# The last twelve loads of a weight stream, each issued only when the load two in front of it has landed

## What was changed

SyncE gets one more wait in front of each of the last twelve tiles of the stream: until the tile two in front has landed. The wait for the free ring slot stays. Order, sizes and destinations of all loads are unchanged.

```diff
 LAST_PARTS = 2
+NEAR_END = 12
+IN_FLIGHT = 2
 WHOLE = ("out", 3, 3)
...
 
                     last = STREAM[n - RAW]
                     sp.wait_ge(mod_made if last[0] == "mod" else w_used, last[1] + 1)
+                if n >= len(STREAM) - NEAR_END:
+
+                    wait_landed(sp, STREAM[n - IN_FLIGHT])
                 if tile == ("mod", 3 * NK - 1):
                     for i in range(LAST_PARTS):
                         sp.dma_start(raw[:, n % RAW, part_cols(i)], w_stream[:, n, part_cols(i)]
```

## The computation

```python
def _layer(x, c, w_ada, b_ada, w_in, w_pool_grp, pool_scale, sinks, w_pool_up, w_attn_up, w_out, ln_g, ln_b):
    mod = jax.nn.silu(c) @ w_ada + b_ada
    shift, scale, gate = jnp.split(mod, 3, axis=-1)
    u = x * (1 + scale[:, None, :]) + shift[:, None, :]
    h = u @ w_in
    p_in, p_gate, q, k, v, a_gate, g_merge = jnp.split(
        h, [OFF_PGATE, OFF_Q, OFF_K, OFF_V, OFF_AGATE, OFF_MERGE], axis=-1)
    y_pool = _pool_mixer(p_in, w_pool_grp, pool_scale) * jax.nn.silu(p_gate)
    y_attn = _sliding_window_attention(q, k, v, sinks) * jax.nn.silu(a_gate)
    g_pool, g_attn = jnp.split(jax.nn.sigmoid(g_merge), N_BRANCHES, axis=-1)
    merged = g_pool * (y_pool @ w_pool_up) + g_attn * (y_attn @ w_attn_up)
    out = merged @ w_out
    return _layernorm(DEEPNORM_ALPHA * x + gate[:, None, :] * out, ln_g, ln_b)
```

## Baseline

| what | before |
|---|---|
| median time, three runs | 501.21 us |
| time of the profiled execution | 500.1 us |
| its span on the slowest core (7) | 498.3 us |
| spans of the eight cores | 494.7 to 498.3 us |
| PE busy | 404.8 us (81%) |
| DVE (VectorE) busy | 336.3 us (67%) |
| ACT (ScalarE) busy | 189.9 us (38%) |
| DMA traffic | 160.21 MB, mean 322 GB/s |
| share of `raw<-w_stream` DMA in the chain of waits that ended last | 49% |

### One profiled run, no edit

The page is one execution under the profiler, slowest core; times in us unless marked ns, Lnnn a source line. Parts: engine busy times, 40 slices in busy tenths (PEclk is TensorE's granted clock), DMA queues, the critical chain, the costliest instruction groups (busy, mean ns, idle before and its releaser), DMA issues.

```text
span 498.3 us, 4205 instructions; the slowest of 8 cores (494.7 to 498.3 us)
## 1 busy us (share of the span) xinstructions
PE 404.8 (81%) x1640; PEld 265.0 (53%) x1640; DVE 336.3 (67%) x322; ACT 189.9 (38%) x192; POOL 0.2 (0%) x4
## 2 busy tenths in 40 slices
PE   4887974786878579875989899987999889999950
PEld 4832321232323224654767678875788567776630
DVE  0446266444626641875988899788777889988986
ACT  2600000000000003553676664545776566675500
POOL 0000000000000000000000000000000000000000
PEclk9987989798889888998899999999899989999985
DMA  8999999999999999999999999999999999999952
GB/s 218 294 337 329 344 339 338 339 314 341 335 339 343 330 337 327 340 324 343 337 336 343 326 344 335 329 337 334 339 335 341 310 343 336 339 341 341 337 178 84
DMA packets 23347, 160.21 MB, mean 322 GB/s; under 512 B 2848, under 2 KB 2976, under 8 KB 4384
## 3 DMA queue, kind: packets, MB, share of 16 engines
q1 hardware_dynamic: 22464, 157.42, 93.8%
q10 hardware_dynamic: 864, 2.53, 2.0%
HBM read 158.89 MB, written 1.05 MB: 321 GB/s over the span
## 4 chain that ended last, share of the span: by engine, by line
DMA 49%; PE 27%; DVE 13%; ACT 6%; issue 3%; ACTq 1%; DVEq 0%; SPq 0%
DMA raw<-w_stream 49%; PE ps L760 6%; DVE lo L487 5%; PE ps L714 5%; PE ps L709 4%; PE ps L710 4%; ACT hi L327 4%; DVE raw L464 3%; PE ps L772 3%; PE ps L722 2%; DVE arena L537 1%; ACT arena L385 1%; PE ps L762 1%; PE ps L765 1%; PE ps L840 1%
## 5 line engine op out<-in xcount | busy, mean ns | idle before, releaser
L487 DVE TENSOR_TENSOR lo<-raw,hi 128x2048 fp32r<-128x2048 f32 x75 | 171.4, 2289 | 54.5 <-ACT hi L327 54.3
L327 ACT CAST hi<-raw 128x2048 fp32r<-128x2048 f32 x75 | 143.0, 1909 | 104.8 <-DMA raw<-w_stream 104.7
L464 DVE CUSTOM_DVE_ANT_0 raw<-raw,c,columns_sb 128x2048 f32<-128x2048 f32 x47 | 110.3, 2347 | 89.9 <-DMA raw<-w_stream 83.2
L760 PE MATMUL ps<-raw,x_in 128*128 128x512 f32 x128 | 78.5, 771 | 43.4 <-DMA raw<-w_stream 35.6
L709 PE MATMUL ps<-hi,u_own 128*128 128x512 f32 x236 | 97.1, 412 | 13.9 <-ACT hi L327 13.7
L710 PE MATMUL ps<-hi,u_own 128*128 128x512 f32 x236 | 94.0, 398 | 0.0
L760 PEld LDWEIGHTS ps<-raw,x_in 128*128 128x128 f32 x128 | 29.8, 244 | 85.7 <-DMA raw<-w_stream 51.1
L714 PE MATMUL ps<-lo,u_own 128*128 128x512 f32 x236 | 66.5, 403 | 5.8 <-DVE lo L487 5.2
L709 PEld LDWEIGHTS ps<-hi,u_own 128*128 128x128 f32 x236 | 45.4, 192 | 28.4 <-ACT hi L327 12.6
L714 PEld LDWEIGHTS ps<-lo,u_own 128*128 128x128 f32 x236 | 42.5, 189 | 24.1 <-DVE lo L487 16.3
L348 ACT CAST u_own<-x_in 128x128 fp32r<-128x128 f32 x16 | 4.8, 298 | 130.6 <-DVE x_in L504 130.6
(11 more groups left out here) (98 smaller groups left out, 238.6 us busy)
## 6 DMA issues: line engine op xcount, KB each, us to landing
raw<-w_stream SPq DMA_DIRECT2D x147, 1024.0 KB, 19.3
x_in<-xt ACTq DMA_DIRECT2D x4, 512.0 KB, 10.6
arena<-w_grp SPq DMA_DIRECT2D x1, 1024.0 KB, 19.2
raw<-w_stream SPq DMA_DIRECT2D x2, 512.0 KB, 18.3
out<-z SPq DMA_DIRECT2D x4, 256.0 KB, 3.2
early<-consts ACTq DMA_DIRECT2D x1, 416.0 KB, 22.5
ident<-identity SPq DMA_DIRECT2D x1, 64.0 KB, 5.4
columns_sb<-cols SPq DMA_DIRECT2D x1, 52.0 KB, 3.7
```

The source lines that it names most:

```text
L327: nc.scalar.copy(hi[:, m % HI], raw[:, slot(("w", m))]).then_inc(w_hi, 1)
L464: nc.vector.tensor_tensor_reduce(out=tile, in0=tile, in1=c2[:], scale=0.5, scalar=bias[:, n:n + 1], op0=ALU.mult, op1=ALU.add, accum_out=m ...
L487: nc.vector.tensor_tensor(lo[:, s], raw[:, s], hi[:, m % HI].bitcast(F32), ALU.subtract).then_inc(w_lo, 1)
L760: nc.tensor.matmul(ps[:, bank], u_full[:, k, T:], raw[:, s, n * NB:(n + 1) * NB], start=k == 0, stop=k == NK - 1)
```

## Timing with the edit

The edit cost 0.9% of the run time.

The change made the kernel slower: 505.04 us (median of five runs, 504.63 to 507.20) against 501.16 us (five runs, 500.43 to 501.63), a ratio of 1.009 with a 95% interval of 1.007 to 1.011, or 3.9 us. Measured a second time on another chip it was 1.0076 (1.0056 to 1.0097). The profiled execution of the changed kernel took 504.63 us, its span is 502.9 us on the slowest core (1); the eight spans are 498.1 to 502.9 us.

A forecast was written before the change was run, and what follows sets the result against it. The prediction took the stream of loads through the DMA engines as the bound. To the kernel before, 501.16 us, it added 1.2 us for uneven flow, with nothing shortened on VectorE or TensorE: 502.4 us, range 499.7 to 506.5 us.

The forecast's parts named there:

- Where the change acts, the loads set the pace, and what they slip goes to the end: Last twelve loads: DMA busy nine tenths or more at about 340 GB/s; each microsecond the last loads slip delays the end.
- The fixed part of a load is about 2.4 us: Gated loads: 2.4 us fixed plus 3.1 transfer is 5.5 us, against two tile times of 6.2; queue stays fed.
- With 3.6 us fixed the loss would be 0.25 us per load: Gated loads: from a 52 KB load's 3.7 us, two tiles every 6.7 us; 3 us lost in twelve.
- A tile lands only when its slowest engine is done, and a queue of two can't smooth an uneven flow: Twelve gated loads: uneven flow of 304 to 361 GB/s costs 0.1 us per load, 1.2 us in all.
- The ragged end: Last slices, 243 to 265 GB/s: a short queue holds engines level, wins up to 1.3 us, ending at 499.9 us.
- the rival that came nearest to it: Twelve gated loads: the case with 3.6 us fixed, 0.25 us lost per load, 3 us in all; no chance of its own.

## Afterwards

### Why the prediction was right in its direction and short in its size

What slowed the kernel is that two loads of 1 MB in flight, each replaced only when a whole MB has landed, don't keep the DMA engines at their rate. The last loads landed 3.52 us apart instead of 3.12, and 0.4 us on the ten steps between the last eleven loads is 4.0 us, where the kernel lost 3.9. With three in flight the loss was gone (ratio 0.9996), with one it was 21.5 us, and with twice as many loads held to two it was 7.9 us. With the same 2 MB outstanding, but in halves by columns and each half replaced by itself, the loads kept the full rate once the queue had run down (3.21 us per tile with the waits, 3.20 without).

- *Where the change acts, the loads set the pace, and what they slip goes to the end.* Right. The work on the engines stayed equal, and a core whose second last tile came 5.4 us later ended 4.4 us later; the other 1.0 us lies in its final stores, whose time varied from core to core before as well.
- *The fixed part of a load is about 2.4 us, taken from a 256 KB store, so a load alone takes 5.5 us and the queue stays fed with 0.7 us to spare.* Too high for the load alone: with one in flight a load landed 4.9 us after its issue, so that the spare time on paper was 1.3 us, not 0.7. The store was no good measure: the four stores were issued within 2.0 us and landed 3.0 to 3.9 us after their issue, so they shared the engines, and they write where a load reads. And with that much to spare the queue still starved. The sum on the mean of a load doesn't describe what two of them do.
- *With 3.6 us fixed the loss would be 0.25 us per load.* That way of losing wasn't the one: by the 4.9 us of a load alone the fixed part is 1.8 us, smaller, and the loss is larger.
- *A tile lands only when its slowest engine is done, and a queue of two can't smooth an uneven flow; priced at 0.1 us per load, 1.2 us in all.* This is the step that failed, in its size: the term measured 0.33 to 0.4 us per load, 3.9 us in all. The uneven slices of 304 to 361 GB/s were named beside the price of 0.1 us, but nothing was worked out from them: it was a guess. The trace of before had what was needed: the first and the last of the 16 engines finished a load 4.84 us apart on the average, over one and a half tile times. A third of the engines' parts of a load were done before the load in front had landed in full. With two in flight these engines can't be that far ahead, since the next load is only issued once the slowest is through, and no part came early any more; the spread shrinks to 1.33 us, and not because the slow ones got faster, as the full landings are further apart than before. Three in flight allow 2.52 us, and that was enough.
- *The ragged end could come from fast engines running ahead, and a short queue would win 1.3 us.* The first half holds, the engines do run ahead; the second doesn't. With three in flight the spread was halved at the full rate and the time stayed within 0.2% of the kernel before. Here the lead of the fast engines cost nothing.

That the measured time lies inside the stated range of 499.7 to 506.5 us owes something to luck. The loss was three times the one in the sum, and the rival that came nearest to it, 3 us in twelve loads, rested on a fixed part that turned out half as long.

How far the cause is shown: that the number of loads in flight costs the time, at each load, is shown by runs. That it is the coarse grain, one whole MB that must have landed everywhere before the next is issued, is shown by one pair of runs, by its rates more than by its times. With each tile loaded in two halves by columns, and as much outstanding, the loads ran at 317 to 328 GB/s on the eight cores in 446 to 474 us, and at 326 to 329 GB/s without the waits. There the waits cost 2.2 us instead of 3.9 to 4.0, and 1.8 us of it stands in the first three tiles (3.72 us per tile instead of 3.12), where the queue of six is let run down. Why running down costs more than the steady state is not shown. That the slowest of 16 engines is what the grain waits for is read from the landing times and wasn't isolated; issuing the next load when half of the engines have landed wasn't tried.

Part of the loss is idle engines and the larger part is slow packets: in the gated stretch the engines were idle 5% of the time, against 1% before, and each packet of 8,192 B took 426 ns instead of 384. The packets' own records say when (means over eight cores, 446 to 474 us). Before the change they took 376 to 393 ns at any time within 3.6 us of a full landing. With two in flight those that started in the first 1.2 us behind a full landing took 388 to 391 ns, and those that started 1.6 to 2.4 us behind it 490 to 506 ns (358 to 364 and 458 to 525 ns when the change was measured again). A load that is alone has its slow packets at its start, 773 ns for the first 16 and 321 ns for the rest. In halves by columns, with 4,096 B per packet, the waits changed little: 202 ns with them, 197 ns without. So slow packets come in bursts when whole loads are held to one or two, and the likeliest reading is that the engines, whose ends of a load are then 1.33 us apart instead of 4.84, also begin a load nearly at once; this is argued, and why a packet is slow there stays open.

### What to carry to other kernels

The depth that a queue needs is not its latency alone divided by the time per load. Here a load alone took 4.9 us and two tile times are 6.2 us, and two in flight still put the landings 9 to 13% further apart (3.40 to 3.52 us instead of 3.12); three (9.2 us) lost nothing. Look at how far apart the parts of one load finish, as that lead must fit into the queue too, and price it from the trace. If loads have to be held back, hold them by smaller pieces, but cut them by columns and not by partitions, and count the one-time loss where the deep queue runs down, here 1.8 us.

### What the hardware showed unexpectedly

- Loads of 64 partitions x 8 KB, the lower and the upper half of a tile one after the other, ran at 220 to 231 GB/s on all eight cores when two tiles were in flight, with the engines fully busy. In the deep queue six cores ran them at 229 to 272 GB/s, core 7 at 309 and core 6 at 344, against 334 to 340 GB/s for 128 partitions x 8 KB with packets of the same size. Eleven tiles loaded in this way cost 17.2 us (512.87 against 495.67 us). Halves by columns with packets of 4 KB ran at about 327 GB/s and cost 0.95 us (497.47 against 496.52 us).
- In an undisturbed deep queue the 16 engines' parts of one 1 MB load finished 4.84 us apart on the average, with a tile time of 3.12 us.
- A load alone moved nothing for 0.9 us after its issue. Then its first 16 packets of 8,192 B took 773 ns on the average and the others 321 ns, most of them 309 ns.
